# Selected attention of the decode tokens: two batches at a time, with its first loads issued during the dilated attention

## The edit

`sa` takes two batches at a time, so that all 128 partitions hold rows: partitions 0 to 63 of the first batch, 64 to 127 of the second. The scores of the two batches go to the two column halves of TensorE's array, and the mask is added for both at once. The values go to four column quarters, one for each batch and key/value head, 64 columns each; before, a batch's matmul computed 128 columns for 64 rows and half of the result was unused. ScalarE, not VectorE, copies the turned probabilities out of PSUM. Four gather buffers replace three. The queries, the new keys and values, the distance table and the first gather are loaded while `sb` still runs. The rounds of the prompt's selection are given out anew over the four pairs. `sb` keeps its steps and uses the table's buffer before `sa` does.

```diff
-def sample_a_phase(nc, hT, vec, cache_kv, new_kv, io, score, pscore, sel_bias, keep):
+class SampleAInputs:
+    def __init__(self, nc, ctx, keep):
+        def sb(name, shape):
+            return ctx.enter_context(nc.sbuf_tensor(f"sa_{name}", shape, F32))
+        self.kv = sb("kv0", [P, STRIDE * 256])
+        self.nat = sb("nat", [P, LS])
+        self.q = sb("q", [HD, H_A, TS])
+        self.k_new = sb("k_new", [P, TS])
+        self.v_new = sb("v_new", [NS, NB, P])
+        self.loaded, self.t_in = keep.sa_loaded, keep.sa_t_in
+    def load(self, sp, hT, vec, new_kv):
+        sp.dma_start(self.q[:, :, :], hT[A_Q:A_Q + H_A * HD, SEQ:T].rearrange("(h e) t -> e h t", e=HD)).then_inc(self.loaded, 16)
+        sp.dma_start(self.k_new[:, :], hT[A_K:A_K + P, SEQ:T]).then_inc(self.loaded, 16)
+        sp.dma_start(self.v_new[:, :, :], new_kv[:, :, P:2 * P].rearrange("b q c -> q b c")).then_inc(self.loaded, 16)
+        for s in range(2):
+            for t in range(NS):
+                first = KIND_FULL * N_HEADS * LV + FAR - PAST - t
+                sp.dma_start(self.nat[s * TS + t:s * TS + (H_A - 1) * NS + t + 1:NS, :],
+                             bass.AP(tensor=vec.tensor, offset=first, ap=[[LV, H_A], [1, LS]])).then_inc(self.t_in, 16)
+    def gather(self, pool, cache_kv, keep):
+        pool.indirect_dma_start(out=self.kv[:, :], out_offset=None, in_=cache_kv.rearrange("n (c j) s g e -> (n c) (j s g e)", j=STRIDE),
+                                in_offset=bass.IndirectOffsetOnAxis(ap=keep.chunk_row[:, 0:1], axis=0)).then_inc(keep.a_kv_in[0], 16)
+def sample_a_phase(nc, cache_kv, score, pscore, sel_bias, pre, keep):
...
+    NP = NB // 2
+        kv = [pre.kv] + [p.sb(f"kv{i}", [P, STRIDE * 256]) for i in range(1, 4)]
...
+        rounds = ((6, 5, 3), (6, 4, 3), (5, 4, 2), (4, 4, 2))
+        def first_fill(m):
+            return 8 + 13 * m
+        def turn_fill(m):
+            return first_fill(m) + (4 if m + 1 < NP else 0)
+        def key_fill(m, s):
+            return 4 * s if m == 0 else first_fill(m - 1) + 9 * s
...
+            for b in range(1, NB):
+                m, s = divmod(b, 2)
+                if m >= 2:
+                    pool.wait_ge(out_ready, m - 1)
+                pool.indirect_dma_start(out=kv[b % 4][:, :], out_offset=None, in_=rows_in_cache,
+                                        in_offset=bass.IndirectOffsetOnAxis(ap=keep.chunk_row[:, b:b + 1], axis=0)).then_inc(kv_in[b % 4], 16)
...
+            def keys(m, s, first, n):
+                b = 2 * m + s
+                pe.wait_ge(kv_in[b % 4], 16 * (b // 4 + 1))
+                for i in range(first, first + n):
+                    f = key_fill(m, s) + i
+                    if f >= 2:
+                        pe.wait_ge(emptied, f - 1)
+                    for j in range(4 * i, 4 * i + 4):
+                        last = pe.transpose(tps[f % 2][:, (j % 4) * P:(j % 4 + 1) * P], kv[b % 4][:, j * 256:j * 256 + P], keep.ident[:, :])
+                    last.then_inc(turned, 1)
+            def scores(m):
+                if m == 0:
                     pe.wait_ge(built, 3)
                     pe.wait_ge(masked, 2)
+                else:
+                    pe.wait_ge(shifted_ready, m)
                 for c in range(0, LS, 512):
                     w = min(512, LS - c)
+                    pe.matmul(logit[:, c:c + w], pick[:, m * P:(m + 1) * P], sel_mask[:, c:c + w], start=True, stop=False)
+                pe.wait_ge(emptied, first_fill(m))
+                pe.wait_ge(kT_new, 2 * m + 2)
+                for c in range(0, LS, 512):
+                    w = min(512, LS - c)
+                    for s in range(2):
+                        last = pe.matmul(logit[s * R:(s + 1) * R, c:c + w], q_blk[:, 2 * m + s, :], kT[:, m % 2, s, c:c + w], start=False, stop=True,
+                                         tile_position=(0, s * R))
                 last.then_inc(logit_ready, 1)
+            def turn(m):
+                pe.wait_ge(probs_ready, m + 1)
+                for i in range(5):
+                    f = turn_fill(m) + i
+                    pe.wait_ge(emptied, f - 1)
+                    if i < 4:
+                        for j in range(4 * i, 4 * i + 4):
+                            last = pe.transpose(tps[f % 2][:, (j % 4) * P:(j % 4 + 1) * P], probs[:, j * P:(j + 1) * P], keep.ident[:, :])
+                    else:
+                        last = pe.transpose(tps[f % 2][0:NS, 0:P], probs[:, PAST:LS], keep.ident[:, :])
+                    last.then_inc(turned, 1)
+            def values(m, first, n):
+                if first == 0 and m:
+                    pe.wait_ge(scaled, m)
+                    pe.wait_ge(mixed, 2 * m)
+                pe.wait_ge(emptied, turn_fill(m) + (first + n + 3) // 4)
+                for j in range(first, first + n):
+                    for s in range(2):
+                        for g in range(2):
+                            r = slice(32 * (2 * s + g), 32 * (2 * s + g + 1))
+                            if j < STRIDE:
+                                at = j * 256 + P + g * HD
+                                x, value = pT[:, j, r], kv[(2 * m + s) % 4][:, at:at + HD]
+                            else:
+                                x, value = pT[0:NS, j, r], v_new[:, 2 * m + s, g * HD:(g + 1) * HD]
+                            last = pe.matmul(outp[r, 0:HD], x, value, start=(j == 0), stop=(j == STRIDE), tile_position=(0, r.start))
+                if first + n == STRIDE + 1:
+                    last.then_inc(out_ready, 1)
+            def turn_out(m):
+                pe.wait_ge(scaled, m + 1)
+                pe.transpose(outp[0:HD, 256:256 + P], o[:, m % 2, :], keep.ident[:, :]).then_inc(o_turned, 1)
+            keys(0, 0, 0, 4)
+            pe.wait_ge(loaded, 48)
+            keys(0, 1, 0, 4)
+            for m in range(NP):
+                scores(m)
+                if m:
+                    turn_out(m - 1)
+                if m + 1 < NP:
+                    keys(m + 1, 0, 0, 4)
+                turn(m)
+                if m + 1 < NP:
+                    keys(m + 1, 1, 0, 2)
+                values(m, 0, 8)
+                if m + 1 < NP:
+                    keys(m + 1, 1, 2, 2)
+                values(m, 8, 9)
+            turn_out(NP - 1)
...
+            copy_keys(0, 0)
+            copy_keys(0, 1)
+            for m in range(NP):
+                if m + 1 < NP:
+                    copy_keys(m + 1, 0)
+                act.wait_ge(shifted_ready, m + 1)
+                if m >= 2:
+                    act.wait_ge(weighed, m - 1)
+                act.activation(probs[:, :], shifted[:, :], ACT.Exp, bias=nmax[:, m % 2:m % 2 + 1], scale=-1.0,
+                               accum_out=total[:, m % 2:m % 2 + 1]).then_inc(probs_ready, 1)
+                if m:
+                    act.wait_ge(out_ready, m)
+                for i in range(5):
+                    f = turn_fill(m) + i
+                    act.wait_ge(turned, f + 1)
+                    if i < 4:
+                        act.copy(pT[:, 4 * i:4 * i + 4, :], tps[f % 2][:, :].rearrange("p (j r) -> p j r", r=P)).then_inc(emptied, 1)
+                    else:
+                        act.copy(pT[0:NS, STRIDE, :], tps[f % 2][0:NS, 0:P]).then_inc(emptied, 1)
+                if m + 1 < NP:
+                    copy_keys(m + 1, 1)
...
+            for m in range(NP):
+                dve.wait_ge(logit_ready, m + 1)
+                if m:
+                    dve.wait_ge(probs_ready, m)
+                dve.tensor_tensor_reduce(out=shifted[:, :], in0=logit[:, 0:LS], in1=table[:, :], scale=-1.0, scalar=FLOOR,
+                                         op0=ALU.add, op1=ALU.min, accum_out=nmax[:, m % 2:m % 2 + 1]).then_inc(shifted_ready, 1)
+                if m:
+                    mix_in(m - 1)
+                done = select(rounds[m][0])
+                dve.wait_ge(probs_ready, m + 1)
+                dve.reciprocal(rinv[:, m % 2:m % 2 + 1], total[:, m % 2:m % 2 + 1]).then_inc(weighed, 1)
+                done = select(rounds[m][1])
+                dve.wait_ge(weighed, m + 1)
+                dve.wait_ge(out_ready, m + 1)
+                if m >= 2:
+                    dve.wait_ge(o_turned, m - 1)
+                dve.tensor_scalar(o[:, m % 2, :], outp[:, 0:HD], rinv[:, m % 2:m % 2 + 1], None, ALU.mult).then_inc(scaled, 1)
+                done = select(rounds[m][2])
+            mix_in(NP - 1)
...
             pool.memset(nat[:, :], 0.0).then_inc(nat_clear, 1)
+            pool.wait_ge(out_ready, 5)
+            sa_in.gather(pool, cache_a_kv, keep)
...
                 sp.dma_start(v_new[:, b % 2, :], new_kv[b, :, 512:1024]).then_inc(v_in[b % 2], 16)
+            sp.wait_ge(tabled, 4)
+            sa_in.load(sp, hT, vec, new_a_kv)
```

(96 more changed lines are left out.)

## The computation

```python
def ab_sample(x, w_in, tab, cache_kv, cache_kidx, page_table, state_kv):
    ...
    past_kv = gather_pages(cache_kv, page_table)
    ...
    k_all = jnp.concatenate([past_kv[:, :, 0], ka], 1)
    v_all = jnp.concatenate([past_kv[:, :, 1], va], 1)
    ...
    o_a = dsa_attend(qa, qi, wi, pos, k_all, v_all, ki_all, tab)
    ...
# in dsa_attend, for each token:
        _, idx = lax.top_k(score, top)
        ...
        logits = jnp.einsum('bqgjd,bqkgd->bqgjk', qg, kg) * SCALE
        bias = tab_a[t5_bucket(dist)].reshape(b, n, top, KV_A, G_A).transpose(0, 1, 3, 4, 2)
        p, _ = masked_softmax(logits + bias, (dist >= 0)[:, :, None, None, :])
        o = jnp.einsum('bqgjk,bqkgd->bqgjd', p.astype(vg.dtype), vg)
```

## The kernel as it stood

| What | Value |
|---|---|
| Time, median of 3 runs | 2688.85 us (2687.15 to 2694.86) |
| The profiled execution, its time beside its span | 2687.19 us, span 2685.4 us |
| Stretch 367 to 580 us (`sb`): TensorE, VectorE, ScalarE busy | 118.1, 175.7, 56.9 of 213 us |
| Stretch 580 to 764 us (`sa`): TensorE, VectorE, ScalarE busy | 132.3, 100.1, 34.3 of 184 us |
| Mean granted clock of TensorE in these two stretches, as a share of full speed | 0.79 and 0.80 |
| First gather of cached rows in `sa`: issued, and first use by TensorE | 582.81 us, 594.08 us |
| Gathers in `sa`, from issue to landing | median 9.5 us (8.3 to 12.6), 8 of them |
| One matmul of the scores over 512 columns, float32, 64 output rows: spacing | 1.07 us for a group of two instructions |
| Scores of one batch from first matmul to last | 5.7 us |
| Weight load of the values, 128x64: median | 230 ns |
| One selection round over 256, 384 and 512 keys | 0.97, 1.25 and 1.52 us |

### Its profile

One profiled execution on the slowest core, in us unless ns is written; L12 is line 12 of the kernel. 1 busy time (PEld: TensorE's weight loads), 2 busy tenths in 40 slices (PEclk: granted clock), 3 DMA queues, 4 the chain that ended last, 5 costly groups with the idle time before them and its releaser, 6 DMA issues. The chain is left out here.

```text
span 2685.4 us, 40758 instructions
## 1 busy us (share of the span) xinstructions
PE 2173.9 (81%) x15250; PEld 1776.5 (66%) x15250; DVE 1326.4 (49%) x2665; ACT 913.0 (34%) x1496; POOL 158.1 (6%) x413
## 2 busy tenths in 40 slices
PE   6796666647867879998996957967999769999897
PEld 1795234424535779997885944535666559999785
DVE  2222338975656535555344235852444544565444
ACT  1120122312136234443332215742444314444332
POOL 0000000000000011110001000000000011111001
PEclk9997858868889979998997967987999879999898
DMA  2445347623132046665212432136332215666321
GB/s 62 144 145 184 84 144 254 247 77 135 63 123 74 36 148 219 207 208 173 79 40 82 106 100 85 42 87 175 142 142 80 79 39 188 219 207 212 121 78 48
DMA packets 167022, 341.02 MB, mean 127 GB/s; under 512 B 37822, under 2 KB 104430, under 8 KB 162906
## 3 DMA queue, kind: packets, MB, share of 16 engines
q1 hardware_dynamic: 151680, 201.01, 24.0%
q10 hardware_dynamic: 11756, 83.75, 9.1%
q0 software_dynamic: 3456, 54.53, 5.3%
HBM read 312.35 MB, written 97.35 MB: 153 GB/s over the span
## 5 line engine op out<-in xcount | busy, mean ns | idle before, releaser
L216 PE MATMUL ffn_acc<-x_h,ffn_wh 128*128 128x288 f32 x1408 | 303.0, 297 | 6.0 <-DVE ffn_wl L208 6.0
L216 PE MATMUL ffn_acc<-x_h,ffn_wl 128*128 128x288 f32 x1408 | 302.6, 296 | 0.0
L216 PE MATMUL ffn_acc<-x_l,ffn_wh 128*128 128x288 f32 x1408 | 302.3, 297 | 0.0
L216 PEld LDWEIGHTS ffn_acc<-x_h,ffn_wh 128*128 128x128 f32 x1408 | 228.1, 190 | 6.2 <-issue 6.2
L216 PEld LDWEIGHTS ffn_acc<-x_l,ffn_wh 128*128 128x128 f32 x1408 | 228.0, 190 | 0.0
L216 PEld LDWEIGHTS ffn_acc<-x_h,ffn_wl 128*128 128x128 f32 x1408 | 227.9, 189 | 0.0
L1696 PE MATMUL ffn_acc<-ffn_wh,x_h 128*128 128x512 f32 x440 | 176.1, 400 | 24.3 <-DVE ffn_wl L208 24.3
L208 DVE TENSOR_TENSOR ffn_wl<-ffn_w,ffn_wh 128x2048 fp32r<-128x2048 f32 (+1 forms) x88 | 154.3, 1755 | 68.3 <-ACT ffn_wh L1737 68.3
L1697 PE MATMUL ffn_acc<-ffn_wl,x_h 128*128 128x512 f32 x440 | 173.4, 394 | 0.0
L1698 PE MATMUL ffn_acc<-ffn_wh,x_l 128*128 128x512 f32 x440 | 173.4, 394 | 0.0
L208 DVE TENSOR_TENSOR x_l<-ffn_hid,x_h 128x1152 fp32r<-128x1152 f32 x44 | 59.8, 1358 | 165.9 <-ACT x_h L1795 165.9
(11 more groups left out here) (402 smaller groups left out, 4495.4 us busy)
## 6 DMA issues: line engine op xcount, KB each, us to landing
out_s_b_kv<-state_b_kv ACTq DMA_DIRECT2D x80, 768.0 KB, 7.7
ffn_w<-ffn_up SPq DMA_DIRECT2D x44, 1024.0 KB, 6.5
ffn_w<-ffn_down SPq DMA_DIRECT2D x44, 512.0 KB, 3.7
sb_k<-state_b_kv SPq DMA_DIRECT2D x8, 2048.0 KB, 13.1
sb_v<-state_b_kv SPq DMA_DIRECT2D x8, 2048.0 KB
proj_ab_w<-w_in_ab SPq DMA_DIRECT2D x11, 1024.0 KB, 5.3
proj_c_w<-w_in_c SPq DMA_DIRECT2D x7, 1024.0 KB, 5.5
hT_ab<-proj_ab_stage ACTq DMA_DIRECT2D x22, 288.0 KB, 2.1
```

Of the source, the lines that this page charges most:

```text
L216: done = pe.matmul(o, weights, x, start=start, stop=stop)
```

## Timing with the edit

Faster: a run takes 2.7% less time than it did.

The kernel takes 2618.6 us (median of 4 runs, 2617.6 to 2619.4) against 2691.4 before: a ratio of 0.9726, 95% interval 0.9712 to 0.974, or 73 us less. The forecast of 2612 us (2600 to 2630) holds the time, 6.6 us too low.

The account below looks back on a forecast made before the run. Selected attention was taken as bound by a chain across engines: three periods of 20.5 us and a last pair of 18.5 end the phase 80 us earlier, less 3 us for late gathers and clock, giving 2612 us, range 2600 to 2630.

Parts of the forecast that it names:

- the deduction for gathers and clock: Selected attention: 3 us taken off the expected gain for gathers that come late and for the clock.
- Shift and exponential cost the same for 128 partitions: Selected attention: both take as long for 128 partitions as for 64, so a pair pays them once.
- Turning the probabilities: Selected attention, after the exponential: turning was put at 2.7 us a pair.
- Values: 136 instructions at 0.03 us: Selected attention: a pair's values at the dilated phase's rate per instruction, about 4.1 us.
- Scores: 5.3 us with the mask: Selected attention: a pair's scores with the mask take about 5.3 us, as one batch's do.
- Three periods of 20.5 us: Selected attention: three pair periods of 20.5 us and a last pair of 18.5 make 80 us.
- VectorE's rounds just fit: Selected attention: selection rounds, up to 15.7 us a pair, with 3 us of VectorE's own work, fit under the period.
- Start: second gather: Start of selected attention: second gather lands about 592 us, so the first shift comes near 604 instead of 606.7.
- The loads in the dilated phase: Dilated phase: bound by VectorE, 176 of 213 us busy, so one more gather costs at most a few us.
- The slower end: Selected attention: quarters don't overlap, halves run one after the other; pair 44 us, kernel near 2705 us; chance of slower 0.03.

## Looking back

### Why the prediction was right in its sum, and where it missed

The prediction was 2612 us (2600 to 2630), and 2618.6 were measured. The main cause of the 73 us saved is what came with the pairs, not the array's parts: with the parts given up and the pairs kept, the kernel took 2637.3 us, 55 us less than the kernel before. In the traces, first shift (VectorE's adding of the distance table to the scores) to last output went from 157.3 us (before) to 107.0 (pairs without parts) to 88.3 (changed kernel): 50 of the 69 us in this stretch came with the pairs, 19 with the parts.

The 50 are not the sharing of shift and exponential alone. One pair of that run took 11.2 us less than two batches before. The way from shift to values gave 4.1 of them. Mask and scores gave 4.2, of which some 3, by an estimate from their rows (1.0 us of mask and 6.35 of scores for two batches, 5.8 for one batch before), come from adding the mask ahead of the scores and not between them. The values gave 4.0, at a granted clock of 1.00 and not 0.55 to 0.65; keys turned among them took 1.0 back. These weren't told apart by runs of their own, nor was the fourth gather buffer. Moving the copies of the turned probabilities to ScalarE can explain little: turning took 4.3 us for a pair and 2.3 to 2.9 for a batch before.

That the sum came within 6.6 us is in part luck. The values were put 1.6 us a pair too high and turning 1.6 too low. The stretch from first shift to last output was put at 83 us, with the deduction for gathers and clock, and took 88.3; the first shift was put 1.5 us too late; and 2.6 us are the kernel before, whose median was 2688.85 us in the forecast and 2691.4 beside the result.

- **Shift and exponential cost the same for 128 partitions.** They do: 2.30 us against 2.29, and 2.01 in both.
- **Turning the probabilities: 2.7 us a pair.** Too low: 4.3 us in the first pair, from the end of the exponential at 607.4 us to 611.7.
- **Values: 136 instructions at 0.03 us, 4.1 us.** Too slow: 2.5 us, 18 ns each, at the upper clock. The dilated phase's rate came from matmuls of 128 columns, the new ones have 64. With the values of a pair's two batches one after the other, 64 rows by 128 columns as before, they took 7.8 us, so quarters without the unused half of the columns make them 3.1 times as fast. With the values alone put back so, the kernel took 2635.1 us, 16.5 more.
- **Scores: 5.3 us with the mask, as for one batch.** 4.7 us (1.04 and 3.72) in the later pairs; 7.2 in the first, at a granted clock of 0.64. With one batch's scores after the other's the 3.72 became 6.35, so the halves are worth a factor of 1.7. But that gained no time that shows: with the scores alone put back so, the kernel took 2617.8 us, against 2618.6. What the halves save in the later pairs, TensorE waits for the next gather.
- **Three periods of 20.5 us; 3 us off for late gathers and the clock.** This is the step that failed. The periods were 18.3, 24.0 and 27.2. The first, which waits for no gather, was shorter, as values and scores took less than put and turning more; the others were stretched by waits of 4.0 and 5.0 us for gathers, which are issued only when the values of the pair two before have read the buffer, and land 8.5 us or more later. After each wait 16 transposes took 3.8 us, not 2.5, at a granted clock of 0.50. With these gathers left out (later pairs computing with old rows) the periods were 19.9, 20.3 and 18.8, near the 20.5, and the stretch 10.5 us shorter. The deduction should have been about 10, not 3.
- **VectorE's rounds just fit.** They do: no shift follows them at once, VectorE waits 0.6 to 1.4 us for scores ahead of each later one. In the last pair they are what the output waits for: values end at 683.5 us, their scaling starts at 686.8. That pair took 18.7 us, 18.5 were expected.
- **Start: second gather landed at 592 us, first shift at 604.** TensorE used it at 591.4, and the shift came at 602.5.
- **The loads in the dilated phase cost at most a few us.** They cost nothing that shows: the phase ended at 578.6 us, at 579.9 in the kernel before, and at 576.6 in the run that moved the loads back; in the other runs with the early loads it ended at 577.3 to 581.0.
- **The slower end: quarters that don't overlap, at 0.16 to 0.2 us each, and halves one after the other.** Refuted: 18 ns each, and halves 1.7 times as fast as one after the other.

The Trainium skill, page "TensorEngine Tiling (Array Packing)", section "Overview", gives as theoretical speedup up to 2 times where the small dimension is at most 64 and up to 4 times where it is at most 32. The 1.7 of the halves (64 rows) and the 3.1 of the quarters (32 rows) stay below these, though the 3.1 also holds the columns left out.

### What to carry to other kernels

When rows are few, put more of the batch on the partitions: the shift took 2.30 us for 128 partitions and 2.29 for 64, so a pair pays it once, and the chain is walked less often. Before a faster stage is credited with its saving, look at what stands between the issue of a transfer and its landing: here the quarters, in a step ahead of a gather's issue, gained 16 us, and the halves, in the step between issue and landing, nothing that shows. Order small loads that everything waits for ahead of large gathers: with the loads moved back to the start of the selected attention, beside four gathers, the last one landed 24 us after its issue and the kernel took 2631.0 us, 12.4 more.

### What the runs showed of the hardware

- Quarters of the array with 64 moving columns in float32: 64 instructions in 1.10 us, 17 ns each; with 128 columns the dilated phase had 80 in 2.38 us, 30 ns each, both at a granted clock of 1.00. Half of the columns took 58% of the time.
- A 512-column chunk of one batch's scores in float32 with its mask matmul in bfloat16 behind it came every 1.33 us in the kernel before. With the masks ahead, and pairs without the array's parts, 8 such chunks of scores and a remainder took 6.35 us, 0.79 a chunk, and the mask of both batches 1.04 us. Both were at a granted clock of 1.00; what the alternation costs was not tested alone.
- The same 32 matmuls of 128 columns and 64 rows took 5.6 to 6.5 us in stretches at a granted clock of 0.55 to 0.65 and 3.33 us at 1.00. The runs don't tell what raised it. A wait can cost more than its length: after 4 and 5 us without work the granted clock was 0.54 for the next 10 us and 0.53 for the next 16. But the clock also fell without such waits: with the late gathers left out, it was as low (0.54 and 0.51) for 7.5 and 6.5 us in the first two pairs.
